# Half of z's projection moved from the convolution stage into the first four SSD chunks of a two-layer hybrid trunk

### Which function is being tuned?

```python
hn = rmsnorm(h, norm_mix_g[0])
proj = hn @ ev_in_w[0]
u, z, xbc, dt_raw = split_cols(proj, (512, 1024, 1536, 16))
y_a = s5_mixer(u, ...)                     # S5 scan, then a gated product
y_b = ssd_mixer(z, xbc, dt_raw, ...)
h = h + jnp.concatenate([y_a, y_b], -1) @ ev_out_w[0]
hn = rmsnorm(h, norm_ffn_g[0])
h = h + (silu(hn @ w_gate) * (hn @ w_up)) @ w_down

def ssd_mixer(z, xbc, dt_raw, ...):
    xbc = silu(causal_depthwise_conv(xbc, conv_w, conv_b))
    ...                                    # chunked scan gives y
    y = y * silu(z)                        # the only use of z
    return rmsnorm(y, norm_g)
```

### What was edited?

Of z's 32 units (16 tiles of 128 tokens by two halves of 512 columns), the 16 of the second 1024 tokens leave `xbc_stream`, whose order of units goes from five to four per group. A new stream, `late_z_stream`, computes them in `mixer0_ffn0`: four units at the end of each of the SSD mixer's first four chunks. Its weights (two tiles of 128x8x512 bf16) and its three result buffers lie in the FFN's activation buffer aT, its PSUM buffers are the FFN's three, and the load of the first quarter of the residual (`begin_h`) moves behind it, from chunk 2. SSD chunk 8 waits for the late stores.

```diff
@@ front
-    weave(C, [s5_run(C, T), xbc_stream(C, hnT, ring, ring_in)], evenly(27, 85))
+    weave(C, [s5_run(C, T), xbc_stream(C, hnT, ring, ring_in)], evenly(27, 69))
@@ xbc_stream
-    N, NZ = 48, 32
-    order = [("x", 3 * i + (0, 1, 0, 2, 0)[j]) if j in (0, 1, 3) else ("z", 2 * i + (j - 2) // 2) for i in range(16) for j in range(5)]
+    N = 48
+    order = [("x", 3 * i + (0, 1, 0, 2)[j]) if j != 2 else ("z", i) for i in range(16) for j in range(4)]
...
-                t, c = z % 16, z // 16
+                t, c = z % 8, z // 8
...
-            if at(step - 1, "z") == 15:
-                g.wait_ge(*z_mm.at(15))
+            if at(step - 1, "z") == 7:
+                g.wait_ge(*z_mm.at(7))
                 g.dma_start(out=ring[2], in_=wslice(Win, 1024, 512)).then_inc(*ring_in[2].inc())
@@ new
+def late_z_stream(C, room, ps, begin_h):
+    nc = C.nc
+    Win = C.I["ev_in_w"][0]
+    hnT = C.hT[:].rearrange("p k t -> p (k t)").bitcast(BF16)[:, 0:KT * L].rearrange("p (k t) -> p k t", k=KT)
+    w = [room[:, 8 * c:8 * c + 8, :] for c in range(2)]
+    zst = [room[:, 16 + n, :] for n in range(3)]
+    w_in = C.slots("z2_w_in", 2, sw=True)
+    z_mm, z_made = C.events("z2_mm", "z2_made")
+    z_stored = C.z2_stored = C.slots("z2_stored", 3)
+    N = 16
+
+    def unit(n):
+        return 8 + n % 8, n // 8
+
+    def pe():
+        for n in range(N):
+            t, c = unit(n)
+            if n % 8 == 0:
+                nc.tensor.wait_ge(*w_in[c].at(0))
+            if n >= 3:
+                nc.tensor.wait_ge(*z_made.at(n - 3))
+            for k in range(KT):
+                ins = nc.tensor.matmul(ps[n % 3][:], hnT[:, k, t * 128:(t + 1) * 128], w[c][:, k, :], start=(k == 0), stop=(k == KT - 1))
+            ins.then_inc(*z_mm.inc())
+            yield
+        nc.tensor.wait_ge(*z_made.at(N - 1))
+        yield
+
+    def act():
+        for n in range(N):
+            nc.scalar.wait_ge(*z_mm.at(n))
+            if n >= 3:
+                nc.scalar.wait_ge(*z_stored[n % 3].at(n // 3 - 1))
+            nc.scalar.activation(zst[n % 3], ps[n % 3][:], AF.Silu).then_inc(*z_made.inc())
+            yield
+        yield
+
+    def dve():
+        for n in range(N):
+            yield
+        nc.vector.wait_ge(*z_mm.at(N - 1))
+        for n in range(N - 3, N):
+            nc.vector.wait_ge(*z_stored[n % 3].at(n // 3))
+        yield
+
+    for c in range(2):
+        nc.gpsimd.dma_start(out=w[c], in_=wslice(Win, 512 + 512 * c, 512)).then_inc(*w_in[c].inc())
...
+    def sp():
+        for n in range(N):
+            t, c = unit(n)
+            nc.sync.wait_ge(*z_made.at(n))
+            nc.sync.dma_start(out=C.d_zs[t * 128:(t + 1) * 128, c * 512:(c + 1) * 512], in_=zst[n % 3]).then_inc(*z_stored[n % 3].inc())
+            yield
+        nc.sync.wait_ge(*z_mm.at(N - 1))
+        begin_h()
+        yield
@@ ssd_stream
+                if i == 8:
+                    for n in range(13, 16):
+                        nc.sync.wait_ge(*C.z2_stored[n % 3].at(n // 3))
...
-            if i == 2 and k == 0:
-                begin_h()
@@ mixer0_ffn0
-    mix = ssd_stream(C, ya, yb, lambda: load_h(0))
+    mem, ps = f_buffers(C), C.psums("f_ps", 3, [128, 512], F32)
+    late_z = late_z_stream(C, mem["aT"], ps, lambda: load_h(0))
+    mix = ssd_stream(C, ya, yb)
...
     plan = plan_of((NT + 2) * 10, [(4 * b + 5) * 10 + 5 for b in range(NB)], {0, 1, 2})
-    weave(C, [mix, ffn_], plan)
+    with_z = []
+    for at, which in enumerate(plan):
+        with_z += [which] + ([2] * 4 if at in (9, 19, 29, 39) else []) + ([2] if at == 39 else [])
+    weave(C, [mix, ffn_, late_z], with_z)
```

More of the change, by code:

```diff
@@ L854, in pe @@
             if z is not None:
-                t = z % 16
+                t = z % 8
                 if t == 0:
-                    t_.wait_ge(*ring_in[2].at(z // 16))
+                    t_.wait_ge(*ring_in[2].at(z // 8))
                 px_free(t_, step - 2)
@@ L1466, in f_stream, with pool, ssd_stream @@
     return {"pe": pe, "act": act, "dve": dve, "pool": pool, "sp": sp}
-def ssd_stream(C, ya, yb, begin_h):
+def late_z_stream(C, room, ps, begin_h):
[40 more added lines that the diff above has]
+        nc.gpsimd.dma_start(out=w[c], in_=wslice(Win, 512 + 512 * c, 512)).then_inc(*w_in[c].inc())
+    def pool():
+        for n in range(N + 1):
+            yield
[7 more added lines that the diff above has]
+        begin_h()
+        yield
+    return {"pe": pe, "act": act, "dve": dve, "pool": pool, "sp": sp}
+def ssd_stream(C, ya, yb):
     nc, I, dtda = C.nc, C.I, C.dtda
@@ L1774, in mix_load @@
             nc.sync.dma_start(out=ya[:], in_=src[:, 0:4, (b + 1) * 512:(b + 2) * 512]).then_inc(*ya_in.inc())
-    mix = ssd_stream(C, ya, yb, lambda: load_h(0))
-    ffn_ = f_stream(C, 0, 12, "p_out0", mix_k, mix_ready, mix_load, f_buffers(C), C.psums("f_ps", 3, [128, 512], F32),
+    mem, ps = f_buffers(C), C.psums("f_ps", 3, [128, 512], F32)
+    late_z = late_z_stream(C, mem["aT"], ps, lambda: load_h(0))
+    mix = ssd_stream(C, ya, yb)
+    ffn_ = f_stream(C, 0, 12, "p_out0", mix_k, mix_ready, mix_load, mem, ps,
                     lambda: None, lambda b: nc.vector.wait_ge(*h_in[b].at(0)), {0, 1, 2})
     plan = plan_of((NT + 2) * 10, [(4 * b + 5) * 10 + 5 for b in range(NB)], {0, 1, 2})
-    weave(C, [mix, ffn_], plan)
+    with_z = []
+    for at, which in enumerate(plan):
+        with_z += [which] + ([2] * 4 if at in (9, 19, 29, 39) else []) + ([2] if at == 39 else [])
+    weave(C, [mix, ffn_, late_z], with_z)
     C.release(m)
```

### What does the profiler show before the change?

The page is one execution under the profiler, slowest core; times in us unless marked ns, Lnnn a source line. Parts: engine busy times, 40 slices in busy tenths (PEclk is TensorE's granted clock), DMA queues, the critical chain, the costliest instruction groups (busy, mean ns, idle before and its releaser), DMA issues.

```text
span 2336.2 us, 35409 instructions; the slowest of 8 cores (2308.2 to 2336.2 us)
## 1 busy us (share of the span) xinstructions
PE 2008.5 (86%) x11428; PEld 937.6 (40%) x11428; DVE 1151.8 (49%) x1685; ACT 820.6 (35%) x1228; POOL 699.7 (30%) x1021
## 2 busy tenths in 40 slices
PE   4677688359999999999779999798988997999997
PEld 1444444123444444444334443344444453444333
DVE  5768786666546546422264333243544453453332
ACT  3145557224515516221231344343331331332411
POOL 5001011354444434323104200122443452453221
PEclk8689899559999999999879999899999998999999
DMA  6422212448999999999643642556898997998796
GB/s 163 63 46 51 45 49 90 111 107 139 151 173 159 152 169 157 140 136 152 111 90 96 142 106 79 134 147 148 140 166 159 169 179 145 167 164 139 116 212 147
DMA packets 239953, 304.11 MB, mean 130 GB/s; under 512 B 79952, under 2 KB 143504, under 8 KB 238112
## 3 DMA queue, kind: packets, MB, share of 16 engines
q0 software_dynamic: 97136, 188.33, 52.3%
q1 hardware_dynamic: 142640, 113.53, 16.8%
HBM read 438.02 MB, written 52.04 MB: 210 GB/s over the span
## 4 chain that ended last, share of the span: by engine, by line
PE 69%; DVE 12%; DMA 6%; issue 5%; ACT 4%; SPq 3%; POOL 1%; DVEq 0%; ACTq 0%; POOLq 0%; PEldq 0%
PE f_ps L1365 12%; PE l_ps L1365 10%; PE l_ps L1867 7%; PE f_ps L1320 7%; PE l_ps L1320 7%; PE l_ps L1342 5%; PE f_ps L1342 4%; DMA a_V<-d_V 2%; PE px L850 2%; PE l_x L2008 2%; SPq L2345 2%; DVE acc L922 2%; PE l_x L2047 1%; DMA l_region<-p_gu 1%; PE l_x L2053 1%
## 5 line engine op out<-in xcount | busy, mean ns | idle before, releaser
L1365 PE MATMUL l_ps<-l_region 128*128 128x512 bf16 x1408 | 330.3, 387 | 13.4 <-DVE l_region L1444 7.5
L1365 PE MATMUL f_ps<-f_hn,f_w 128*128 128x512 bf16 x1408 | 320.6, 382 | 7.4 <-DVE f_aT L1421 4.4
L1867 PE MATMUL l_ps<-l_region 128*128 128x512 bf16 x1024 | 240.9, 388 | 8.0 <-SPq L162 3.4
L1365 PEld LDWEIGHTS l_ps<-l_region 128*128 128x128 bf16 x1408 | 136.7, 99 | 179.5 <-issue 37.6
L1365 PEld LDWEIGHTS f_ps<-f_hn,f_w 128*128 128x128 bf16 x1408 | 134.8, 98 | 176.2 <-issue 22.4
L1292 POOL DMA_DIRECT2D l_region<-p_gu x176 | 94.8, 539 | 230.5 <-PE l_ps L1365 175.0
L1320 PE MATMUL l_ps<-l_region 128*128 128x512 bf16 x704 | 156.9, 379 | 0.0
L1320 PE MATMUL f_ps<-f_aT,f_w 128*128 128x512 bf16 x704 | 155.6, 379 | 0.0
L1292 POOL DMA_DIRECT2D f_w<-p_gu x176 | 94.7, 540 | 194.5 <-PE f_ps L1365 152.0
L1867 PEld LDWEIGHTS l_ps<-l_region 128*128 128x128 bf16 x1024 | 100.1, 100 | 122.9 <-issue 21.1
L1878 ACT ACTIVATE l_region<-l_ps 128x512 bf16<-128x512 f32 x128 | 76.0, 597 | 201.6 <-PE l_ps L1867 191.2
(11 more groups left out here) (372 smaller groups left out, 3351.7 us busy)
## 6 DMA issues: line engine op xcount, KB each, us to landing
f_w<-p_gu POOLq DMA_DIRECT2D x176, 256.0 KB, 5.9
l_region<-p_gu POOLq DMA_DIRECT2D x176, 256.0 KB, 8.5
f_w<-p_dn POOLq DMA_DIRECT2D x64, 352.0 KB, 9.8
l_region<-p_dn POOLq DMA_DIRECT2D x64, 352.0 KB, 9.4
l_region<-p_out POOLq DMA_DIRECT2D x64, 256.0 KB, 5.6
f_w<-p_out POOLq DMA_DIRECT2D x64, 192.0 KB, 5.1
l_region<-p_vg POOLq DMA_DIRECT2D x9, 1024.0 KB, 10.4
hT<-p_xT SPq DMA_DIRECT2D x4, 2048.0 KB, 20.4
```

What stands on the lines that cost most here:

```text
L1365: ins = t_.matmul(ps[i % 3][:], w[:, k, :], hn[:, k, :], start=(k == 0), stop=(k == KT - 1))
L1867: ins = nc.tensor.matmul(C.P3[n % 3][:], hnT[:, k, t * 128:(t + 1) * 128], w_ring[i % 3][:, k, :], start=(k == 0), stop=(k == KT - 1))
```

### How fast was the old version?

| | us |
|---|---|
| time before, median of 3 runs | 2332.23 (2329.25 to 2334.48) |
| the profiled execution's own time | 2337.73 |
| its span, slowest core (core 5) | 2336.2 (cores: 2308.2 to 2336.2) |
| TensorE busy in the span | 2008.5 (86%) |
| VectorE busy | 1151.8 (49%) |
| ScalarE busy | 820.6 (35%) |
| GpSimd busy | 699.7 (30%) |

### What did the forecast say?

It took VectorE at its densest rate (91%) to limit the convolution stage, neither engine being full, and each chunk's chain the SSD part. Terms -24 + 18 = -6 us gave 2326 us, range 2306 to 2345.

### Did it help?

Run time stayed within half a per cent, up by 0.29%.

Before 2334.67 us (median of 15 runs on the same chips), after 2341.52 us; the ratio is 1.0029, 95% interval 1.0016 to 1.0043: slower, by about 6.8 us. The two profiled executions don't show that by their own times (2337.73 us before, 2335.98 us after), so what follows compares stages.

What follows compares the result with a forecast made beforehand.

Steps and rivals of the forecast that it cites:

- The convolution stage's gain: Convolution stage: 30.5 us of TensorE's work leaves, VectorE keeps 212 us at some 85%, stage takes 250 us, 24 us saved.
- The moved units' weights "land inside the slack": SSD chunks 0 to 3: loading the weights of the moved z units fits into slack, with no time added to the sum.
- the residual's load: SSD stage: the load of h, now later, also lands inside the slack, with no time added to the sum.
- The chunks' slip: Chunks 0 to 3: fourth unit's PSUM wait delays each 3 us at full clock, 7 at half; 4.5 taken, 18 us total.
- The strongest way to the slower side: Clock stays 0.50 through the batches, chunks slip 32 us, convolution stage gives only 18: 2346 us; slower overall had chance 0.23.

### Why was the prediction wrong?

The forecast was 6 us faster (24 us out of the convolution stage, 18 us into the chunks). The kernel became 6.8 us slower (ratio 1.0029, 1.0016 to 1.0043). The main cause: the SSD stage up to the FFN's first gate product grew by 23.2 us (129.9 to 153.1, median of the cores), more than the 20.8 us by which the convolution stage shortened. 9.6 us of it lie ahead of the stage's first product, behind the loads of the moved units' weights; 13.5 us lie in the chunks, and about half of that is a wait of the fourth of each four moved units for a PSUM buffer.

**The convolution stage's gain: right, a little large.** The step was that 30.5 us of TensorE's work leave and that VectorE, which keeps its 212 us, would fill 85% of a stage of 250 us. 28.3 us of TensorE's work left (218.3 to 190.0), VectorE fills 83% of 254 us (210.91 us busy), and the stage ends 20.8 us sooner instead of 24. With the late units left out altogether the FFN's first gate product came 20.5 us sooner (524.5 against 545.0 us), so nothing of the gain is lost on the way. That VectorE sets the stage's length fits these shares; no run changed VectorE's work to test it.

**The moved units' weights "land inside the slack": this step failed.** The loads were priced at nothing, with no row read for them. The changed kernel issues two loads, 1 MB each as stored, in the same microsecond in which the stage begins and sends for its first chunk. The 12 KB of x_AT, on which VectorE's first product waits, landed 9.7 us after issue instead of 3.5, and that product began 15.2 us after VectorE's first instruction of the stage instead of 5.6. On the slowest cores 2.3 us of this come ahead of the load's own flight: SyncE's issue of the load just ahead (x_LT) took 3.05 us instead of 0.46, so x_AT was issued 5.3 us into the stage instead of 3.0. In the kernel before, with the loads alone added and nothing that read them, it began 20.9 us after, and the time to the first gate product grew by 15.0 us; why by more than in the changed kernel isn't known. The row that would have told it was there before the change: VectorE idle 5.62 us at that very place, released by the DMA of x_AT. The stage began with a DMA wait on its chain, so a load put beside it needed a price. The Trainium skill, "DMA: Bandwidth & Descriptors", section "Queues, rings and completion order", says that a DMA engine takes turns between the queues that have work for it, one packet at a time. By that a small load from one queue can be stretched by a large one on another. The trace is in keeping with it, 3.5 us against 9.7 us for the same 12 KB, though it doesn't show the turns themselves. Nor is it a mere matter of order: with the weights sent behind the inputs, the first product came 5.9 us after the stage's start again, but the first moved units then waited 5.36 us for the weights, and only 3.4 of the 9.6 us came back. For the residual's load, which the same step put at nothing, that held: from the fourth chunk's gating product (Y*z) to the FFN's first gate product the kernel takes 46.9 us, 47.4 before, and issuing that load one step later left the whole at 153.3 us (153.1 with the change).

**The chunks' slip: the wait was foreseen, and the size came out partly by luck.** The step was that the fourth unit of a batch (four z units at the end of a chunk) needs a PSUM buffer back, that the SiLU that frees it stands behind the state's cast and a table load on ScalarE, and that a chunk slips 3 to 7 us, 18 us in all. The trace shows that wait (TensorE idle 4.40 us ahead of the second batch's fourth unit, chunks 23.9, 21.1 and 20.9 us apart instead of 18.0), with 13.5 us in all. But it is only about half of the loss: moving only the place of ScalarE's SiLUs, ahead of the normalization and the cast, cut the time from the stage's start to the first gate product by 7.4 us (153.1 to 145.7) and made the kernel faster than before (ratio 0.9977, 0.9962 to 0.9991). Of the 6.3 us that remained, 3.6 lie ahead of the first chunk's gating product, where the first batch's 32 matmuls stand (9.01 us in a row, with no wait for a buffer). The clock adds less than the fourth units alone suggest: one that started after 4.40 us of idling took 3.57 us for its eight matmuls, one after 2.87 us took 3.41 (granted clock 0.53 there), and one after 1.63 us took 1.89 us (granted clock 1.00), but the three units ahead took 6.43 and 6.40 us in the first two cases and 7.97 us in the last, so that each of these batches came to 9.8 to 10.0 us of TensorE's time, against 8.4 to 9.6 us with the SiLUs moved.

The table loads were another candidate for this slip. They stayed when the SiLUs moved, and 7.4 us went all the same. The Trainium skill, "ScalarE: Activation LUTs", section "What ACT_TABLE_LOAD costs", gives about 1283 ns for the load and another 1380 ns of drain for a switch. The trace agrees on the load (1.28 us) and not on the drain: the load began at 441.81 us, 0.03 us after the end of the cast before it, and the SiLU behind it began at 443.10, 0.01 us after its end. Here the measurement decides, and a switch costs 1.3 us.

**The sum.** Forecast -24 + 18 = -6 us. Measured at the first gate product -20.8 + 9.6 + 13.5, which by single medians is +2.3 us, and +1.9 us by the start of that product itself. The two terms that were forecast came to -7.3 us together, against -6 us foreseen, so the sign hung on the term that was left out. That -7.3 lies so near to -6 is luck in part: the gain was 3.2 us too large and the slip 4.5 us too large, and the two misses offset each other. The strongest way to the slower side had been seen in the clock staying at half; it rose instead (from 0.50 to 0.75 over 415 to 512 us), and the loss came without it.

**What stays open.** The gate product begins 1.9 us later, and the time is 6.8 us longer (at least 3.7 by the interval). From there to the last gate product of layer 0 there is no difference (561.6 and 561.1 us). The other 5 us aren't in the profiled executions at all: from the gate product to the last instruction these take 1773.5 us before and 1773.6 us after (medians of the cores, which range from 1760 to 1789 us), so single executions can't tell where they lie. For two variants the two measures agree: moving the SiLUs' place gave -4.4 us at the gate product and a ratio of 0.9977, issuing the residual's load a step later +2.6 us and 1.0009. With the fourth unit's wait mostly gone, 6.3 us remain in the chunks (131.0 against 124.7 us from VectorE's first product to the gate product). The batches' own TensorE time, the two table loads and late inputs could make them up; no run took these apart.

### What carries over to other kernels?

Work that fills the idle time of an engine brings its operands with it: before moving it, look at what the first instruction of the receiving stage waits for. If that is a DMA, give a new load beside it a price; here it was paid whichever was issued first. A load issued a stage earlier, into room that is free there, is the next thing to try; no run here did. When a batch has one unit more than it has buffers, put the work that gives the first buffer back ahead of the chain's own work on that engine; here that was a matter of two steps in the plan and worth 7.4 us. The stream's closing waits must stay behind: moved along with the batches, they took back 4.7 of the 7.4 us.

### What did the runs show of the hardware?

Two loads on GpSimd's queue, 1 MB each as stored, made small loads on SyncE's queue take about three times as long (x_AT 3.5 to 9.7 us, x_LT 3.5 to 11.2 us), and took 18.1 us themselves. One of SyncE's issues beside them took 3.05 us where it had taken 0.46. TensorE came back slower from some pauses between batches: on the slowest core eight 512-column matmuls took 1.89 us after 1.63 us of idling and 3.41 to 3.57 us after 2.87 to 4.40 us, while on another core (core 6) they took 1.89 us after 2.83 us, so the pause alone doesn't decide it. And added TensorE work sped up the work beside it: in the chunks most of the scores' groups of eight 128x64 products took 0.39 to 0.40 us where all took 0.58 to 0.59 us before, as the granted clock rose from 0.50 to 0.75 over 415 to 512 us.
